# GLA and mLSTM heads of a two-layer decoder trunk: from chunks of 64 tokens with states to tiles of 128 tokens without states

## The edit

The chunk becomes the tile of 128 tokens, of which there are two. A head then needs no state: three score products of 128x128 (tile 0 with itself, tile 1 with itself, and the queries of tile 1 with the keys of tile 0), three value products of 128 rows (one into the outputs of tile 0, two summed into those of tile 1). Turned keys, increments, states, their copies and the scaled queries `qs` go, and so does the second broadcast of a row over partitions (L854). Scores get two banks in turn. For GLA the cumulated log decay runs over a whole tile; its exponentials are taken relative to token 63 of the tile, and the far product gets keys times the decay to the end of tile 0 and queries of tile 1 times the decay of its middle. For mLSTM the far weights come from a third 128x128 piece of the same exponential.

```diff
--- before.py
+++ after.py
@@ -23,7 +23,7 @@
 HEADS = 4
 DK = 128
 DV = 256
-CH = 64
+CH = P
 NCH = S // CH
 RANK = 16
 CONV_W = 4
...
@@ -279,12 +279,11 @@
         gkup = sb("gkup", [RANK, 512])
         gbias = sb("gbias", [HEADS, 2])
         lrT = sb("lrT", [RANK, S])
-        sT = sb("sT", [P, 2, TT * P])
-        wT = scratch[:, 0:2, :]
-        kn = scratch[:, 5, :].rearrange("p (a k) -> p a k", k=P)
-        st = sb("st", [P, 3, DV + 1])
-        qs = scratch[:, 2:4, :]
-        dexp = scratch[:, 4, :]
+        sT = sb("sT", [P, 2, 3 * P])
+        flat_scratch = scratch[:, :, :].rearrange("p a s -> p (a s)")
+        wT = flat_scratch[:, 0:6 * P].rearrange("p (r w) -> p r w", r=2)
+        dexp = flat_scratch[:, 6 * P:9 * P]
+        middle = sb("middle", [P, HEADS])
         ssum = sb("ssum", [P, 2, TT * HEADS])
         rstd = sb("rstd", [P, 2, TT * HEADS])
         ssum2 = sb("ssum2", [P, TT])
@@ -292,11 +291,10 @@
         rstd2 = sb("rstd2", [P, TT])
         den = sb("den", [P, TT])
         rows = sb("rows", [P, S])
-        mrow = sb("mrow", [HEADS, S + NCH])
+        mrow = sb("mrow", [HEADS, S])
         grow = am[0:HEADS, :, :].rearrange("p a (r s) -> p (a r) s", s=S)
         mst = sb("mst", [HEADS, NCH + 1])
         cols = sb("cols", [P, TT, P])
-        sdec = sb("sdec", [P, HEADS, NCH])
         kT = gg[:, :, :].rearrange("p a (b c) -> p (a b) c", c=S)
         prob = e1[:, :, :].rearrange("p (r a) m -> p r a m", r=2)
         probT = cum[:, 0:TT, :]
...
@@ -634,10 +631,6 @@
                                    in_=causal[:, :].rearrange("p (a t) -> p a t", a=TT), compare_op=ALU.is_ge, fill=0.0,
                                    base=0, pattern=[[0, TT], [1, P]], channel_multiplier=-1))
             ordered()
-
-            v = causal[:, :].rearrange("p (a c t) -> p a c t", a=TT, c=2)
-            did(pool.affine_select(out=v, in_=v, compare_op=ALU.is_ge, fill=0.0, base=0,
-                                   pattern=[[0, TT], [-CH, 2], [0, CH]], channel_multiplier=1))
 
             v = restart[:, :].rearrange("p (c t) -> p c t", t=CH)
             did(pool.affine_select(out=v, in_=v, compare_op=ALU.not_equal, fill=0.0, base=0,
@@ -827,91 +820,56 @@
                 def head_scores(n):
 
                     h = n % HEADS
+                    ps = bank[2 + n % 2]
                     if n == 0:
                         pe.wait_ge(L["gla_in"], past("gla_in") + 1)
                     if n == HEADS:
                         pe.wait_ge(L["qk_ready"], past("qk_ready") + 1)
-                    if n > 0:
-                        pe.wait_ge(L["h_masked"], past("h_masked") + n)
-                    q_, k_, turned_ = ((gqT[:, h, :], gkT[:, h, :], gkeT[:, h, :]) if n < HEADS else
-                                       (qk[:, h, :], qk[:, HEADS + h, :], qk[:, HEADS + h, :]))
+                    if n > 1:
+                        pe.wait_ge(L["h_masked"], past("h_masked") + n - 1)
+                    q_, k_, far_q, far_k = ((gqT[:, h, :], gkT[:, h, :], gkeT[:, h, P:], gkeT[:, h, 0:P]) if n < HEADS else
+                                            (qk[:, h, :], qk[:, HEADS + h, :], qk[:, h, P:], qk[:, HEADS + h, 0:P]))
                     for a in range(TT):
-                        pe.matmul(bank[2][:, a * P:(a + 1) * P], k_[:, a * P:(a + 1) * P], q_[:, a * P:(a + 1) * P],
+                        pe.matmul(ps[:, a * P:(a + 1) * P], k_[:, a * P:(a + 1) * P], q_[:, a * P:(a + 1) * P],
                                   start=True, stop=True)
-                    for a in range(TT):
-                        ins = pe.transpose(bank[2][:, (TT + a) * P:(TT + a + 1) * P], turned_[:, a * P:(a + 1) * P],
-                                           ident[:, :])
-                    ins.then_inc(L["h_scores"], 1)
+                    pe.matmul(ps[:, TT * P:(TT + 1) * P], far_k, far_q, start=True, stop=True).then_inc(L["h_scores"], 1)
 
                 def head_rows(n):
 
+                    h = n - HEADS
+                    if h > 1:
+                        pe.wait_ge(L["h_dexp_in"], past("h_dexp_in") + h - 1)
+                    pe.matmul(bank[4 + h % 2][:, 0:S], pick[:, h, :], mrow[:, :], start=True, stop=True)\
+                        .then_inc(L["h_bcast"], 1)
+
+                def head_values(n, a):
+
                     h = n % HEADS
-                    if n >= HEADS:
-                        pe.wait_ge(L["h_state"], past("h_state") + 3 * n - 1)
-                        if n > HEADS:
-                            pe.wait_ge(L["h_qs"], past("h_qs") + h)
-                        pe.matmul(bank[3][:, 0:S + NCH], pick[:, h, :], mrow[:, :], start=True, stop=True)
-                        pe.matmul(bank[4][:, 0:S], pick[:, h, :], grow[:, 5, :], start=True, stop=True)\
-                            .then_inc(L["h_bcast"], 1)
-
-                def head_values(n, r, a):
-
-                    h = n % HEADS
-                    return gv[r, a, h * DV:(h + 1) * DV] if n < HEADS else mv[r, a, h, :]
-
-                def head_increments(n, chunks):
+                    return gv[:, a, h * DV:(h + 1) * DV] if n < HEADS else mv[:, a, h, :]
+
+                def head_outputs(n):
 
                     width = DV if n < HEADS else DV + 1
-                    if n == 0:
+                    weight = sT[:, n % 2, :] if n < HEADS else wT[:, n % 2, :]
+                    if n % HEADS == 0:
                         for j in range(2):
                             for a in range(TT):
-                                wait_moved(pe, "g_v", j, a)
-                    if n == HEADS:
-                        for j in range(2):
-                            for a in range(TT):
-                                wait_moved(pe, "m_v", j, a)
-                    pe.wait_ge(L["h_keys_sb"], past("h_keys_sb") + n + 1)
-                    if n > 0:
-                        pe.wait_ge(L["h_state"], past("h_state") + 3 * n)
-                    if n >= HEADS:
-                        pe.wait_ge(L["h_qs"], past("h_qs") + n - HEADS + 1)
-                    for c in chunks:
-                        r = slice((c % 2) * CH, (c % 2 + 1) * CH)
-                        if c == 2:
-                            pe.wait_ge(L["h_state"], past("h_state") + 3 * n + 1)
-                        pe.matmul(bank[(5, 3)[c % 2]][:, 0:width], kn[r, c // 2, :], head_values(n, r, c // 2),
-                                  start=True, stop=True).then_inc(L["h_dstate"], 1)
-
-                def head_outputs(n):
-
-                    h = n % HEADS
-                    width = DV if n < HEADS else DV + 1
-                    weight = sT[:, n % 2, :] if n < HEADS else wT[:, n % 2, :]
-                    query = gqT[:, h, :] if n < HEADS else qs[:, n % 2, :]
+                                wait_moved(pe, "g_v" if n == 0 else "m_v", j, a)
                     pe.wait_ge(L["h_masked"], past("h_masked") + n + 1)
                     if n > 0:
                         pe.wait_ge(L["h_outsb"], past("h_outsb") + TT * n)
-                    for a in range(TT):
-                        for c in (2 * a, 2 * a + 1):
-                            r = slice((c % 2) * CH, (c % 2 + 1) * CH)
-                            ins = pe.matmul(bank[6 + a][r, 0:width], weight[r, c * CH:(c + 1) * CH], head_values(n, r, a),
-                                            start=True, stop=(c == 0))
-                            if c > 0:
-                                pe.wait_ge(L["h_state"], past("h_state") + 3 * n + c)
-                                ins = pe.matmul(bank[6 + a][r, 0:width], query[:, c * CH:(c + 1) * CH], st[:, c - 1, 0:width],
-                                                start=False, stop=True)
-                        ins.then_inc(L["h_out"], 1)
+                    pe.matmul(bank[6][:, 0:width], weight[:, 0:P], head_values(n, 0), start=True, stop=True)\
+                        .then_inc(L["h_out"], 1)
+                    pe.matmul(bank[7][:, 0:width], weight[:, TT * P:(TT + 1) * P], head_values(n, 0), start=True, stop=False)
+                    pe.matmul(bank[7][:, 0:width], weight[:, P:TT * P], head_values(n, 1), start=False, stop=True)\
+                        .then_inc(L["h_out"], 1)
 
                 def gap(i):
                     if 0 <= i - 2 < 2 * HEADS:
                         head_outputs(i - 2)
-                    if 0 <= i - 1 < 2 * HEADS:
-                        head_increments(i - 1, range(NCH - 2))
                     if i < 2 * HEADS:
                         head_scores(i)
-                    if 0 <= i - 1 < 2 * HEADS:
-                        head_increments(i - 1, (NCH - 2,))
-                    if i < 2 * HEADS:
+                    if HEADS <= i < 2 * HEADS:
                         head_rows(i)
 
                 for k in GAP_BLOCKS:
@@ -921,8 +879,7 @@
 
                 pe.wait_ge(L["h_outsb"], past("h_outsb") + TT * 2 * HEADS)
                 pe.wait_ge(L["h_masked"], past("h_masked") + 2 * HEADS)
```

(104 more changed lines are left out.)

## What the kernel has to compute

```python
D_MODEL, SEQ, DEPTH = 1024, 256, 2            # BATCH = 1
GLA_HEADS = M_HEADS = 4                       # keys of 128, values of 256 per head
GLA_CHUNK = M_CHUNK = 64

def gla_chunked(q, k, v, log_a):
    """S_t = diag(a_t) S_{t-1} + k_t^T v_t, o_t = q_t S_t."""
    ...
    cum = jnp.cumsum(log_a.astype(f32).reshape(b_, n_, c_, h_, dk), axis=2)
    q_dec = q * jnp.exp(cum)
    scores = jnp.einsum('bnthd,bnshd->bnhts', q_dec, k * jnp.exp(-cum))
    scores = jnp.where(causal, scores, 0.0)
    o_intra = jnp.einsum('bnhts,bnshv->bnthv', scores, v)
    cum_last = cum[:, :, -1]
    k_end = k * jnp.exp(cum_last[:, :, None] - cum)
    d_state = jnp.einsum('bnshd,bnshv->nbhdv', k_end, v)
    ...                                       # scan over chunks: a * state + ds
    o_inter = jnp.einsum('bnthd,nbhdv->bnthv', q_dec, s_prev)
    return (o_intra + o_inter).reshape(b_, s_, h_, dv)

def mlstm_chunked(q, k, v, log_i, log_f):
    """C_t = f_t C_{t-1} + i_t v_t k_t^T, n_t = f_t n_{t-1} + i_t k_t,
    h_t = (C_t q_t) / max(|n_t . q_t|, 1), with running-max stabiliser."""
    ...                                       # same chunk scheme, weights exp(dmat - max)

def hybrid_mixer(h, w_in, ...):
    z = h @ w_in
    ...                                       # split into the parts of both head groups and their gates
    o_gla = gla_chunked(...)
    o_gla = (_head_rms_norm(o_gla, gla_norm) * jax.nn.silu(g_g.astype(f32))).astype(h.dtype)
    ...
    o_m = mlstm_chunked(...)
    o_m = (_head_rms_norm(o_m, m_norm) * jax.nn.sigmoid(m_o.astype(f32))).astype(h.dtype)
    merged = jax.nn.sigmoid(a_gla) * (o_gla @ gla_proj) + jax.nn.sigmoid(a_m) * (o_m @ m_proj)
    return merged @ w_out

def reference(x, mem, ...):
    for l in range(DEPTH):
        x = x + hybrid_mixer(rms_norm(x, norm_mix[l]), ...)
        x = x + cross_attention(rms_norm(x, norm_xattn[l]), rms_norm(mem, norm_mem[l]), ...)
        h = rms_norm(x, norm_ffn[l])
        x = x + (swiglu(h, ...) if l % 2 == 0 else moe_swiglu(h, ...))   # 8 experts, top 2
    return rms_norm(x, norm_final)
```

## The kernel as it stood

| what | before |
|---|---|
| time, median of 3 | 2209.09 us (2208.81 to 2210.95) |
| profiled execution: time, span | 2208.49 us, 2206.4 us |
| TensorE (PE) busy | 2091.8 us, 95% of the span |
| VectorE (DVE) busy | 1506.9 us, 68% |
| ScalarE (ACT) busy | 1318.7 us, 60% |
| mean granted TensorE clock | 0.982 |
| chain that ended last | PE 84%, DVE 9%, ACT 4%, issue 2% |
| moved by DMA | 522.44 MB, mean 237 GB/s |

### One profiled run, no edit

How to read it: one execution, slowest core, us unless ns; L and a number is a source line. 1 busy time by engine, 2 the same in 40 slices (tenths; PEclk the granted TensorE clock), 3 DMA queues, 4 the chain that set the end, 5 groups by cost and what they waited for, 6 DMA issues and landing times.

```text
span 2206.4 us, 26216 instructions
## 1 busy us (share of the span) xinstructions
PE 2091.8 (95%) x10142; PEld 1689.4 (77%) x10142; DVE 1506.9 (68%) x1471; ACT 1318.7 (60%) x1311; POOL 22.8 (1%) x54
## 2 busy tenths in 40 slices
PE   6999999979997999999987999999999999999997
PEld 5866678868886976677876888878788887878886
DVE  3764566444554674556447888888888888888886
ACT  4655545544444655655545767667676766777675
POOL 2100000000000000000000000000000000000000
PEclk9999999989998999999998999999999999999999
DMA  5552445425543552354537999999899999989896
GB/s 156 157 171 77 135 159 165 153 96 172 190 156 106 164 172 82 114 168 153 170 115 264 367 344 354 341 346 366 331 364 336 353 348 345 361 331 367 330 359 232
DMA packets 195403, 522.44 MB, mean 237 GB/s; under 512 B 5912, under 2 KB 40864, under 8 KB 195280
## 3 DMA queue, kind: packets, MB, share of 16 engines
q1 hardware_dynamic: 193856, 518.28, 65.8%
q0 software_dynamic: 1136, 1.43, 0.3%
q10 hardware_dynamic: 288, 1.05, 0.2%
HBM read 519.69 MB, written 1.05 MB: 236 GB/s over the span
## 4 chain that ended last, share of the span: by engine, by line
PE 84%; DVE 9%; ACT 4%; issue 2%; DMA 0%; DVEq 0%; ACTq 0%; POOLq 0%
PE psum L720 25%; PE psum L722 25%; PE psum L721 24%; DVE sb_wlo L1729 3%; ACT sb_whi L1285 2%; PE psum L1126 1%; PE psum L901 1%; PE psum L897 1%; PE psum L1111 1%; PE psum L1143 1%; DVE sb_qk L1822 1%; DVE sb_Blo L1719 1%; PE psum L882 1%; PE psum L963 1%; DMA sb_xn<-in_mem_dram 0%
## 5 line engine op out<-in xcount | busy, mean ns | idle before, releaser
L2159 DVE TENSOR_TENSOR sb_mlo<-sb_mraw,sb_mhi 128x2048 fp32r<-128x2048 f32 x336 | 767.9, 2292 | 143.1 <-ACT sb_mhi L1599 140.2
L1599 ACT ACTIVATE sb_mhi<-sb_mraw 128x2048 fp32r<-128x2048 f32 x336 | 643.8, 1919 | 291.4 <-PE psum L722 291.4
L1729 DVE TENSOR_TENSOR sb_wlo<-sb_raw,sb_whi 128x1024 fp32r<-128x1024 f32 (+1 forms) x310 | 373.9, 1208 | 405.1 <-ACT sb_whi L1285 402.3
L1285 ACT ACTIVATE sb_whi<-sb_raw 128x1024 fp32r<-128x1024 f32 (+1 forms) x310 | 323.6, 1046 | 372.2 <-PE psum L722 352.3
L720 PE MATMUL psum<-sb_mhi,sb_Bhi 128*128 128x512 f32 x896 | 367.7, 410 | 2.3 <-DVE sb_Blo L2164 2.2
L722 PE MATMUL psum<-sb_mhi,sb_Blo 128*128 128x512 f32 x896 | 353.4, 394 | 0.0
L721 PE MATMUL psum<-sb_mlo,sb_Bhi 128*128 128x512 f32 x896 | 353.4, 394 | 0.0
L720 PE MATMUL psum<-sb_whi,sb_Hhi 128*128 128x512 f32 (+1 forms) x664 | 265.6, 400 | 13.2 <-DVE sb_Hlo L2038 5.1
L721 PE MATMUL psum<-sb_wlo,sb_Hhi 128*128 128x512 f32 (+1 forms) x664 | 260.4, 392 | 0.0
L722 PE MATMUL psum<-sb_whi,sb_Hlo 128*128 128x512 f32 (+1 forms) x664 | 260.1, 392 | 0.0
L720 PEld LDWEIGHTS psum<-sb_mhi,sb_Bhi 128*128 128x128 f32 x896 | 168.7, 188 | 46.4 <-issue 9.2
(11 more groups left out here) (317 smaller groups left out, 2515.0 us busy)
## 6 DMA issues: line engine op xcount, KB each, us to landing
sb_mraw<-in_moe_w_dram SPq DMA_DIRECT2D x170, 2048.0 KB, 8.3
sb_raw<-in_w_in_dram SPq DMA_DIRECT2D x64, 1024.0 KB, 5.1
sb_raw<-in_ffn_w_dram SPq DMA_DIRECT2D x30, 1024.0 KB, 5.1
sb_raw<-in_x_wkv_dram SPq DMA_DIRECT2D x16, 1024.0 KB, 5.2
sb_raw<-in_gla_proj_dram SPq DMA_DIRECT2D x8, 1024.0 KB, 5.0
sb_raw<-in_m_proj_dram SPq DMA_DIRECT2D x8, 1024.0 KB, 5.0
sb_raw<-in_w_out_dram SPq DMA_DIRECT2D x8, 1024.0 KB, 5.0
sb_raw<-in_x_wq_dram SPq DMA_DIRECT2D x8, 1024.0 KB, 5.2
```

Source lines behind the costliest of these rows:

```text
L1285: act.activation(split_piece(whi, k, p, kind, w)[0:rows], raw_piece(k, p, kind, w)[0:rows], ACT.Copy)\
L1599: act.activation(ring(n)[0], raw_part(n), ACT.Copy).then_inc(L["m_hi"], 1)
L1729: dve.tensor_tensor(split_piece(wlo, k, p, kind, w)[0:rows], raw_piece(k, p, kind, w)[0:rows], split_piece(whi, k, p, kind, w)[0:rows].bit ...
L2159: dve.tensor_tensor(lo, raw_part(n), hi.bitcast(F32), ALU.subtract).then_inc(L["m_lo"], 1)
```

## Forecast, written ahead of the run

TensorE was taken to bound the eight gate-projection blocks: 53.7 us of its head work and 5.5 us of state waits go, 59.2 us, hence 2149.9; with 2 to 3 us back, 2152 us, between 2142 and 2164.

## On the chip

Run time went down by 2.5%.

The kernel after takes 2153.68 us (median of 4 runs, 2151.74 to 2154.3), the kernel before 2209.81 us beside it: 56.1 us less, ratio 0.9745 (95% interval 0.9731 to 0.976).

What follows compares the result with a forecast made beforehand.

Steps and rivals of the forecast that it cites:

- comes off the end nearly one for one: In the gaps of the eight gate-projection blocks, work leaving TensorE's stream shortens the kernel almost equally; TensorE busy 39.29 of 40 us.
- The first mis-sized term: TensorE's head work in the gaps: 98.6 us before, 44.9 after, so 53.7 us go; value products at 0.58 us each.
- The second mis-sized term: Waits: 5.5 us on state copies go; 2 to 3 us return through late weight splits and one more front subtraction.
- the round trip through ScalarE's exponential: In the shorter gaps this stays, so a few weight splits may come late; part of the 2 to 3 us allowed.
- The way to the other side: Denser projections lose granted clock: some 65 us of further work takes twice its time, about 2215 us; chance of slower 0.01.

## Afterwards

### Why the prediction was right

The prediction was 2152 us with a range of 2142 to 2164; 2153.68 us were measured. Its mechanism held, but two of its terms were mis-sized in opposite directions.

**The main cause: TensorE's own head work went away in a stage that TensorE bounds.** The head stage of a layer is its eight blocks of gate projections, with the work of the heads in the gaps between their weight pieces. The prediction said that what leaves TensorE's stream in these gaps comes off the end nearly one for one. The two head stages shrank from 277.2 to 219.2 us, 58.0 us, and the whole kernel by 56.1. Taking only the state copies and key copies off VectorE and ScalarE, with all of TensorE's products left in place, brought 9.8 us, so the other engines' savings aren't the main cause. Giving TensorE alone four more value products a head in the kernel after cost 15.0 us for 27.5 us of work; 10.6 us of it filled waits that TensorE had, and 1.9 us stay unexplained.

**The first mis-sized term: the steps of TensorE.** The prediction took 53.7 us off the stream, with the three value products of a head at the 0.58 us of a step of the kernel before. They take 0.43 to 0.44 us, which is 16 x (1.73 - 1.31) = 6.7 us more off the stream. Layer 0, at full clock in both kernels, shows the whole: 28.2 us less, although the waits rose from 3.1 to 5.7 us, so the stream itself lost 30.8 us, 61.6 us in two layers. The 0.58 was no price of a product of that size; it was 0.43 us and a change of the tile shape of about 0.15 us (0.577 - 0.43) behind it. In the kernel before, products on 64x64 and on 128x64 pieces of the array took turns, so that each step had such a change and only the first two products ran side by side. Grouped by shape, and with nothing else changed, the same seven products took 2.02 us a head instead of 3.46. With each value product of the kernel after cut into two of 64 columns, the two halves took 0.43 us together, and the kernel 2153.86 us. The Trainium skill's page "TensorEngine Tiling (Array Packing)" says under "Key Properties" that changing the tiling mode, and not just the tile, drains TensorE, and that different tiles can run in parallel; the steps of these two runs agree with both. So of the 61.6 us, 23 are the end of the alternation (16 heads x 1.44 us, as the regrouped products show), and the other 38.6 are fewer products, transposes and broadcasts, with whatever changes of shape went with them, which no run separates. Regrouping alone gained only 9.6 us, because TensorE then waited 12.1 us for the states instead of 5.5, and, as far as the traces tell, because the granted clock was 0.91 over 40 us and 0.94 over 30 us in two stretches that had 1.00 before.

**The second mis-sized term: the waits.** The prediction let 5.5 us of waits on the states go, as they did, and allowed 2 to 3 us for late weight splits and one more subtraction over 128x1024 in the front, the part of a layer ahead of its head stage. The head stages now have 11.4 us of other waits, and the front has 2.8 us more. In the head stages the round trip through ScalarE's exponential, which the prediction named, is the larger part. In the kernel after, VectorE waits 2.31 us for ScalarE's exponential, and its norm work and the next weight split stand behind that (timeline of VectorE):

```profile
195.97 0.35 DVE L1861 TENSOR_SCALAR sb_scratch<-psum,sb_cols 128x128 f32<-128x128 f32 x1
198.63 0.56 DVE L1864 SCALAR_TENSOR_TENSOR sb_scratch<-psum,sb_scratch 128x384 f32<-128x384 f32 x1 [2.31 <-ACT sb_scratch L1365]
...
199.46 2.05 DVE L1884 SCALAR_TENSOR_TENSOR sb_xn<-sb_xn,sb_rstd,sb_gg 128x256 f32<-128x256 f32 x4
201.54 1.23 DVE L1675 TENSOR_TENSOR sb_wlo<-sb_raw,sb_whi 128x1024 fp32r<-128x1024 f32 x1
```

And ScalarE over the same time, where a table load (ACT_TABLE_LOAD) stands ahead of the exponential and another ahead of the gate's function:

```profile
196.50 0.19 ACT L1360 ACTIVATION_READ_ACCUMULATOR sb_junk<-sb_gqk 128x1 f32 x1
196.70 1.28 ACT L1365 ACT_TABLE_LOAD   x1
197.99 0.53 ACT L1365 ACTIVATE sb_scratch<-sb_scratch 128x384 f32<-128x384 f32 x1
198.55 1.06 ACT L1242 ACTIVATE sb_whi<-sb_raw 128x1024 fp32r<-128x1024 f32 x1
199.62 1.28 ACT L1269 ACT_TABLE_LOAD   x1
200.92 1.23 ACT L1269 ACTIVATE sb_mo<-psum 128x512 f32<-128x512 f32 x2
```

TensorE's next block waits at 201.66 us, for 0.69 us, until ScalarE has read the gate's bank. With 12.33 us from gap to gap this series of loads, exponential, copies and splits fitted; with 8.33 it doesn't always. Replacing the exponential by a copy, which also takes away its table loads, took the waits of a layer from 5.7 to 1.1 us and the time to 2145.65 us; moving 2.05 us of VectorE's norm work out of each of two gaps took away one wait of 1.45 us a layer and 0.9 us of the time. So ScalarE's series is the larger part of what came back. Of the load, the Trainium skill's page "ScalarE: Activation LUTs" states 1283 ns under "What ACT_TABLE_LOAD costs", and the traces have the same 1283 ns. The same section of the Trainium skill adds a drain of about 1380 ns, 2.66 us for a switch in all; here the measurement differs: the rows above show no such pause, as 1.30 us pass from the end of the instruction ahead (196.69) to the start of the exponential (197.99).

**The front.** The subtraction over 128x1024 takes 1.22 us on VectorE and stands ahead of a weight split that TensorE then waits for. VectorE, then TensorE, in the kernel after:

```profile
84.74 1.22 DVE L1791 TENSOR_TENSOR sb_cum<-sb_gkeT 128x1024 f32<-128x1024 f32 x1
86.00 1.22 DVE L1675 TENSOR_TENSOR sb_wlo<-sb_raw,sb_whi 128x1024 fp32r<-128x1024 f32 x1
```

```profile
87.28 0.39 PE L713 MATMUL psum<-sb_Hhi,sb_whi 128*128 128x256 f32 x1 [1.14 <-DVE sb_wlo L1675]
```

Waits on `sb_wlo` in the front rose from 0.4 to 1.8 us in each layer, 2.8 us together. This was read from the traces and not tried by itself.

**The balance.** 61.6 us off the stream of the head stages, less 5.2 us by which the waits of the head stages rose (3.1 to 5.7 us a layer) and 2.8 us in the front, makes 53.6 us; the head stage of layer 1 was granted 0.99 before and 1.00 after and gained 1.6 us by it. That is 55.2 us, and the spans differ by 55.1. The balance is less exact than it looks, since other differences outside the head stages happen to cancel: TensorE's first wait is 1.0 us longer after (17.4 against 16.4 us), and the 50 us behind the head stage of layer 0 are 1.6 us shorter (52.2 to 50.6), at a granted clock of 1.00 instead of 0.97. The forecast was 53.7 + 5.5 - 2.1 = 57.1. That it came so close is partly luck: the gain on the stream was forecast 7.9 us too small, and the change of the waits was off by 11.4 us the other way (3.4 us fewer forecast, 8.0 us more measured).

**The way to the other side.** The prediction priced a loss of granted clock in the denser stream at up to 65 us. It didn't come: both head stages of the kernel after have a granted clock of 1.00, and the mean of the whole rose from 0.982 to 0.984.

### What to carry to other kernels

Take TensorE's cost from the steps between starts, and ask of each step whether the tile shape changed there: a product's price in a mixed sequence isn't its price among its like, and grouping by shape is a small change to try before the algorithm is changed (here it brought 9.6 us by itself). When a stage loses nearly a quarter of TensorE's work (134.6 to 104.0 us busy in the head stage of layer 0), count the serial chain of the other engines per period (here table loads, exponential, copies, splits) against the new period and not the old one; their average busy share hides it. And added products cost less than their steps while they fill such waits: here 15.0 us for 27.5 us of work.

### What the hardware showed that was not expected

- A change of tile shape between plain float32 products of 256 columns costs about 0.15 us (0.577 us a step against 0.43), and two 128*64 products on different halves of the array run in the time of one of 128*128 (0.43 us the pair).
- The kernel before with its products only regrouped was granted 0.91 of the full 2.4 GHz between 860 and 900 us and 0.94 between 200 and 230 us, where the kernel before had 1.00; TensorE was busy 36.26 of 40 us and 27.48 of 30 us there. The kernel after, with 34.37 busy of 40 us between 190 and 230 us, had 1.00. Why the one fell and the other didn't stays open.
